# Head means as four 64x64 products in four quarters of the array, from squares with exchanged row halves

## What was changed

The product with the 128x128 matrix is replaced by two products of 64x64 for each tile, with the diagonal blocks of `head_mean`, each in one quarter of the array. The squares of tile j = 1 are written with their row halves exchanged, by two instructions of 64 partitions instead of one of 128, so that its two products use the two quarters off the diagonal. TensorE waits once, for both tiles of squares, instead of once for each.

```diff
             def head_norm(n, sq):
+                pe.wait_ge(*of_layer(head_sq, 2 * n + 2))
                 for j in range(2):
-                    pe.wait_ge(*of_layer(head_sq, 2 * n + j + 1))
-                    mm(M[2 + j][:, :], head_mean, sq[:, j, :]).then_inc(head_ms, 1)
+                    for hp in range(2):
+                        rows, of = slice(64 * hp, 64 * hp + 64), slice(64 * ((hp + j) % 2), 64 * ((hp + j) % 2) + 64)
+                        i = mm(M[2 + j][rows, :], head_mean[of, of], sq[of, j, :])
+                    i.then_inc(head_ms, 1)
...
+            def squares_of(j, o, src, s, scale=1.0):
+
+                if j == 0:
+                    do(act.activation(o, src, ACT.Square, scale=scale), s)
+                else:
+                    do(act.activation(o[64:128], src[0:64], ACT.Square, scale=scale))
+                    do(act.activation(o[0:64], src[64:128], ACT.Square, scale=scale), s)
+
             def head_out(m):
...
                         do(act.activation(chunks(m.O), bank, ACT.Copy, scale=m.oscale))
-                        do(act.activation(chunks(m.SQ), bank, ACT.Square, scale=m.oscale), head_sq if a else None)
+                        squares_of(j, chunks(m.SQ), bank, head_sq if a else None, scale=m.oscale)
...
                     act.wait_ge(*of_layer(ms["mh_ready"], j + 1))
-                    do(act.activation(MSQ[:, j, :], MOO[:, j, :], ACT.Square), head_sq)
+                    squares_of(j, MSQ[:, j, :], MOO[:, j, :], head_sq)
```

## What the kernel has to compute

```python
def head_rmsnorm(y, g):
    y = y * lax.rsqrt(jnp.mean(y * y, axis=-1, keepdims=True) + EPS)
    return y.reshape(y.shape[0], y.shape[1], -1) * g.astype(jnp.float32)
...
y_a = jax.nn.sigmoid(m_o.astype(f32)) * head_rmsnorm(hm, m_norm)       # mLSTM
y_b = jax.nn.silu(g_r.astype(f32)) * head_rmsnorm(og, gla_norm)        # GLA
y_d = jax.nn.silu(r_g.astype(f32)) * head_rmsnorm(oh, hg_norm)         # HGRN2
```

## The kernel as it stood

| what | value |
|---|---|
| time, median of 3 runs | 2030.61 us |
| span of the profiled execution | 2028.1 us |
| TensorE busy | 1999.2 us (99%) |
| VectorE busy | 961.2 us (47%) |
| ScalarE busy | 913.2 us (45%) |
| GpSimd busy | 1062.4 us (52%) |
| mean granted TensorE clock | 0.998 |

### Its profile

The page is one execution under the profiler, slowest core; times in us unless marked ns, Lnnn a source line. Parts: engine busy times, 40 slices in busy tenths (PEclk is TensorE's granted clock), DMA queues, the critical chain, the costliest instruction groups (busy, mean ns, idle before and its releaser), DMA issues. The chain is left out here.

```text
span 2028.1 us, 32997 instructions
## 1 busy us (share of the span) xinstructions
PE 1999.2 (99%) x12983; PEld 1667.4 (82%) x12983; DVE 961.2 (47%) x1448; ACT 913.2 (45%) x1561; POOL 1062.4 (52%) x1364
## 2 busy tenths in 40 slices
PE   7999999999999999999999999999999999999998
PEld 7788888878998888888897888878788888888887
DVE  6665799845234321211257567997541532211112
ACT  6744554334545542423356536243454544433323
POOL 4564453746744555546466435457377355546451
PEclk9999999999999999999999999999999999999999
DMA  5422233323432333333333232323334233333332
GB/s 176 113 76 76 74 84 86 93 89 94 144 101 68 95 98 99 94 99 97 96 85 90 73 80 79 79 76 97 99 121 129 69 90 97 95 98 99 94 99 73
DMA packets 202678, 191.24 MB, mean 94 GB/s; under 512 B 25658, under 2 KB 200220, under 8 KB 202140
## 3 DMA queue, kind: packets, MB, share of 16 engines
q1 hardware_dynamic: 202524, 189.15, 32.1%
HBM read 184.90 MB, written 3.15 MB: 93 GB/s over the span
## 5 line engine op out<-in xcount | busy, mean ns | idle before, releaser
L598 POOL TENSOR_TENSOR w_lo<-w_raw,w_hi 128x256 fp32r<-128x256 f32 (+1 forms) x680 | 554.2, 815 | 938.2 <-ACT w_hi L1190 937.9
L605 PE MATMUL gemm<-work_split,w_hi 128*128 128x512 f32 (+1 forms) x2048 | 599.6, 377 | 1.8 <-POOL w_lo L599 1.7
L605 PE MATMUL gemm<-h_hi,w_hi 128*128 128x512 f32 (+1 forms) x1456 | 575.9, 396 | 2.3 <-POOL w_lo L599 2.3
L605 PE MATMUL gemm<-h_lo,w_hi 128*128 128x512 f32 (+1 forms) x1456 | 567.3, 390 | 0.0
L605 PE MATMUL gemm<-h_hi,w_lo 128*128 128x512 f32 (+1 forms) x1456 | 567.0, 389 | 0.0
L599 POOL TENSOR_TENSOR w_lo<-w_raw,w_hi 128x256 fp32r<-128x256 f32 (+1 forms) x680 | 557.9, 821 | 0.0
L1190 ACT ACTIVATE w_hi<-w_raw 128x512 fp32r<-128x512 f32 (+1 forms) x680 | 384.0, 619 | 237.7 <-DMA w_raw<-in_mlp_w_dram 185.9
L605 PEld LDWEIGHTS gemm<-work_split,w_hi 128*128 128x128 f32 x2048 | 375.3, 188 | 73.3 <-issue 2.5
L605 PE MATMUL gemm<-work_split,w_lo 128*128 128x512 f32 (+1 forms) x1024 | 384.9, 376 | 0.0
L605 PEld LDWEIGHTS gemm<-h_hi,w_hi 128*128 128x128 f32 (+1 forms) x1456 | 272.7, 187 | 66.0 <-issue 4.2
L605 PEld LDWEIGHTS gemm<-h_hi,w_lo 128*128 128x128 f32 (+1 forms) x1456 | 272.7, 187 | 58.4
(11 more groups left out here) (302 smaller groups left out, 1743.7 us busy)
## 6 DMA issues: line engine op xcount, KB each, us to landing
w_raw<-in_mlp_w_dram SPq DMA_DIRECT2D x256, 256.0 KB, 2.7
w_raw<-in_w_in_dram SPq DMA_DIRECT2D x224, 256.0 KB, 2.8
w_raw<-in_xattn_w_kv_dram SPq DMA_DIRECT2D x64, 256.0 KB, 2.8
w_raw<-in_w_branch_dram SPq DMA_DIRECT2D x32, 256.0 KB, 2.7
w_raw<-in_w_out_dram SPq DMA_DIRECT2D x32, 256.0 KB, 2.7
w_raw<-in_xattn_w_q_dram SPq DMA_DIRECT2D x32, 256.0 KB, 2.8
w_raw<-in_xattn_w_o_dram SPq DMA_DIRECT2D x32, 256.0 KB, 2.7
work<-in_x_dram SPq DMA_DIRECT2D x4, 512.0 KB, 6.5
```

Source lines behind the costliest of these rows:

```text
L598: pool.tensor_tensor(lo[:, 0:half], raw[:, 0:half], hi[:, 0:half].bitcast(F32), ALU.subtract)
L605: return pe.matmul(o, w, a, start=start, stop=stop, skip_group_check=True)
```

## A guess before measuring

The prediction took TensorE, busy 99% of the span and working in order, to bound the kernel. Its terms, -4.5 + 6.2 + 0.8 = +2.5 us, gave 2033.0 us, range 2029.5 to 2039.5.

## Timing with the edit

The kernel needs nearly the same time, 0.22% more.

| | before | after |
|---|---|---|
| time, median of 20 runs | 2031.12 us (2029.7 to 2032.49) | 2035.07 us (2033.12 to 2040.2) |
| ratio, 95% interval | | 1.0022 (1.0016 to 1.0028) |
| span of the profiled execution | 2028.1 us | 2033.7 us |
| TensorE busy | 1999.2 us | 1999.4 us |
| ScalarE busy, instructions | 913.2 us, 1561 | 917.1 us, 1571 |

The kernel became 4 us slower. The waits of TensorE in the kernel after (who waited for whom: total us, times, longest) show where. Two lines belong to the change and have no counterpart before: the wait for the second half of the squares (L1303), and one (L1497) for a copy in the mLSTM branch that ScalarE makes behind four weight splits.

The account below looks back on a forecast made before the run.

Parts of the forecast that it names:

- its likeliest class, within 0.2%: Whole kernel: time within 0.2% of the kernel before, chance 0.58, against faster 0.07 and slower 0.35.
- That the four quarters work at the same time: Head means: four 64x64 products in distinct quarters overlap, taking two passes' time, 0.86 us, instead of 1.72 us.
- What a mean saves: Each head mean on TensorE: it should take 0.9 to 1.0 us and save 0.75 us.
- That a square of half the partitions costs as much as a whole one: ScalarE's second-pair squares: twice the instructions add 0.84 us in the two linear branches, 0.67 us in the mLSTM.
- The stalls for the squares: TensorE waits at the means: 0.8 and 1.0 us in linear branches, 1.1 and 1.6 us in mLSTM; together 6.2 us.
- That all six means save (4.5 us): All six head means, mLSTM included: each saves 0.75 us of TensorE time, 4.5 us together.
- The later factors: First branch: factors come 0.8 us later, just when the next scores want them, costing an estimated 0.4 us per layer.

Follow-up runs that it names:

- the kernel with a wait of 3.64 us: The changed kernel with ScalarE splitting the following block's weights ahead of its mLSTM squares: 2038.46 us against 2030.43, ratio 1.0038.

## Afterwards

### Why the prediction held, and where its steps were off

The main cause of the measured 2035.07 us against 2031.12 (ratio 1.0022, interval 1.0016 to 1.0028) is ScalarE's second instruction for the squares. That instruction delays the squares and, more costly, the weights of the next block, which ScalarE splits behind them. With the squares in two instructions and the old products the kernel lost 3.2 us (2033.68 against 2030.43 us); with the new products and squares in one instruction it was as fast as before (2030.27 against 2030.43 us). The two do not quite add up to the 4 us of the whole change; the 0.9 us that are left lie within the intervals, and no run takes them apart. The forecast was a saving of 4.5 us on TensorE against 6.2 us of waiting for squares and 0.8 us for later factors, 2033.0 us. It was 2 us short, inside its range of 2029.5 to 2039.5, and its likeliest class, within 0.2%, just missed: the measured ratio lies at the border, above it by its best value. That it came so near is in part luck: it left out the weights behind the mLSTM squares (1.65 us more loss than forecast), the half clock (1.5 us in the profiled execution) and 1.0 us of longer waits behind the linear branches' means, and on the other side that later waits absorb 1.65 us.

- **That the four quarters work at the same time**, read off shorter products of before, held: 1.02 us for eight passes, against 1.72 us for the four passes of the full array. What a mean saves was put at 0.75 us. It saved 0.5 us where nothing else waited (from the large product ahead to the second one behind: 1.67 us against 2.18): 0.70 us at the products, less 0.1 us each for the step into the quarters (0.32 us instead of 0.23) and for the step out of them (0.33 us). The Trainium skill, TensorEngine Tiling (Array Packing), Tiling Modes, says that a change of the tiling mode drains TensorE; the two steps, each longer by 0.1 us, fit that, though the records, whose ends are modelled, do not show a drain as such.
- **That a square of half the partitions costs as much as a whole one** (0.84 us more in the linear branches, 0.66 in the mLSTM) held: 0.38 us for 64x256 as for 128x256, 0.63 us for 64x512 as for 128x512.
- **The stalls for the squares** were put at 0.8 and 1.0 us in the two linear branches and at 1.1 and 1.6 us in the mLSTM's two layers. TensorE started the means late by 0.6 and 0.8 us, and by 1.6 us in both layers of the mLSTM. In the linear branches stall and saving were both put too high by about 0.2 us, and the errors cancel: the net cost was 0.0 and 0.25 us, and the forecast's terms give 0.05 and 0.25.
- **That all six means save (4.5 us)** is the step that failed. The forecast counted the two mLSTM means like the others. But TensorE waited there, already before, for weights that ScalarE splits only behind its squares (0.63 and 1.13 us), and a shorter mean only lengthens that wait: 1.6 us after the change. The net cost there was 1.75 and 1.1 us, not 0.35 and 0.85; 0.65 of the 1.75 is VectorE slowed by GpSimd's work beside it, which also comes with the mLSTM branch left as it was. With the weights split between the two squares the changed kernel took 2031.35 us against 2030.87 for the kernel before, a loss of 0.5 us in place of 4. What the four other means save is also given back: in the kernel with one square instruction TensorE gained 2 us at them and lost most of it at later waits for ScalarE and GpSimd, and some to half clock. There the other engines set the pace, though TensorE is busy 98% of the span.
- **The later factors** were put at 0.4 us a layer, at one place. There are two places where TensorE waits longer behind a mean: behind the HGRN2 mean (0.5 us), and in the gate-row products behind the GLA mean (0.4 us), where it waits for a copy by ScalarE and not for factors; together 0.9 us a layer. The second is there with the squares in one instruction too (0.5 us), so it is not the late squares alone. 0.75 to 0.9 us a layer were absorbed at later waits.
- **The clock** was not in the forecast. The profiled execution after had 3.4 us at half clock (1.2 GHz) behind two waits of 1.4 and 1.6 us in the mLSTM of layer 1, worth 1.5 us. In 7 of the 20 runs the mean granted clock was 0.996 or less (median 2036.6 us), in the other 13 it was 0.997 or more (median 2034.2 us); in 27 runs of the kernel before it was never under 0.997. So roughly 1 us of the 4, and most of the long upper tail to 2040.2 us, go with the clock. It is a rough split, for the mean also counts half clock at the start of an execution: the profiled execution after reads 0.997 with its stretch at the mLSTM, and so does that of the kernel with two square instructions and the old products, which had none there and two near its start. That the waits brought the half clock about is argued from this and from the kernel with a wait of 3.64 us, whose clock fell for 6.8 us; it was not taken apart by a run. Against a simple rule speaks that layer 0 of the same execution had waits of 1.40 and 1.61 us and kept its full clock, and that the kernel with one square instruction had half clock after waits of 0.77 and 1.16 us.

### What to carry to other kernels

Cutting work on the engine that is busy 99% brought nothing here where its next step waited for a chain over other engines (2030.27 against 2030.43 us with the shorter products alone): look at the wait that stands behind the work, not only at the one ahead of it. An instruction added to an engine that runs its program in order delays what is queued behind it, and here the weights of the next block cost more than the squares. And where idle time on an engine is filled with other work, ask which neighbour slows down: the changed kernel lost 4 us against the kernel before, with the same five weight splits moved to one earlier place it lost 8 us (2038.46 against 2030.43 us), and with them eight microseconds behind that place 0.5 us (2031.35 against 2030.87 us).

### What the runs showed of the hardware

- fp32 products of 64x64 and 512 columns in four quarters: all four first passes start within 0.02 us, all four second passes 0.48 us behind them, not product by product; the eight take 1.02 us, against 1.72 us for the four passes of two 128x128 products.
- ScalarE's squares of 64 partitions take as long as those of 128: 0.38 us for 64x256 and 128x256, 0.63 us for 64x512 and 128x512.
- GpSimd's subtractions (128x256, each half of a `w_lo` block) and VectorE slow each other: a 128x512 product of VectorE took 1.16 us beside them instead of 0.69, eight scalings of 128x64 4.04 instead of 2.29 us, and GpSimd's subtractions up to 1.20 instead of 0.73 us beside such products; the reciprocal stayed at 3.35 us. Small operations pay most: a scaling of 0.25 us took 0.66 to 0.79 us, about as long as the subtraction of 0.75 us that ran beside it, while GpSimd kept its pace. The Trainium skill, Advanced Engine Details and Errata, GPSIMD Details, says that GpSimd shares a read and a write interface with VectorE and conflicts with VectorE instructions that run in a 2-port perf mode or have two SBUF inputs; the trace agrees for the product, which has two inputs. The scalings have one tensor input and slowed down as well; in which mode they ran, no run here shows.
- Waits of 1.4 and 1.6 us with 1 us of 64x64 products between them were followed by 3.4 us at half clock in layer 1 and by none in layer 0 of the same execution.
